# Reordering the recurrent-head loop: a moved row computation, and the block splits dealt differently among the level exponentials

### Which function is being tuned?

```python
proj = h @ w_in[l]
a_q, a_k, a_v, a_z, g_q, g_f, g_i, g_z = jnp.split(proj, offsets, axis=-1)
...
logf = jnp.log(lb + (1.0 - lb) * jax.nn.sigmoid(fr))
k = (1.0 - lb) * jax.nn.sigmoid(-fr)
def step(S, xs):                       # one chunk of tokens of one head
    qn, kn, vn, ln = xs
    b = jnp.cumsum(ln, axis=2)
    inter = jnp.einsum('bhcd,bhde->bhce', qn * jnp.exp(b), S)
    diff = b[:, :, :, None, :] - b[:, :, None, :, :]
    decay = jnp.exp(jnp.where(tril[None, None, :, :, None], diff, -jnp.inf))
    A = jnp.einsum('bhtd,bhtsd,bhsd->bhts', qn, decay, kn)
    intra = jnp.einsum('bhts,bhse->bhte', A, vn)
    k_dec = kn * jnp.exp(b_last[:, :, None, :] - b)
    S_new = jnp.exp(b_last)[..., None] * S + jnp.einsum('bhsd,bhse->bhde', k_dec, vn)
    return S_new, inter + intra
...
o = _rms(o, o_g)                       # per head, over its 128 channels
hg = _hgrn2(...) * jax.nn.silu(g_z)
```

### What does the change do?

The change adds no computation and takes none away; it moves calls in the four lists. On ScalarE, `out_logs(i - 1)` (a logarithm over the sum of squares, and the release of `ps_x`) leaves its place ahead of `forgets(i)` and is joined with `out_rows(i - 1)` (an exponential over the same row), behind `diag(i)`. `keys_turned` and `level_exp` 3 come ahead of `pair_high(second, 5)`, and `level_exp` 4 and 5 ahead of `pair_high(second, 6)`. At a head's start, the gate's softplus and `pair_highs` come ahead of `pair_high(first, 2)`. VectorE follows: `read_pair(second, 0)`, `diff` 4 and `masked` 1 stand ahead of `pair_low(second, 5)`; `masked` 7 behind `pair_low(first, 3)`. TensorE gets five of its small pieces one to two steps earlier.

```diff
@@ TensorE, hg_pairs
-                    pair_product(first, 2, {3: turn_pairs(i - 1), 5: chunk_states(i - 1)})
+                    pair_product(first, 2, {1: turn_pairs(i - 1), 5: chunk_states(i - 1)})
@@
-                pair_product(second, 3, {1: turn_keys(i), 5: level(i, 0)})
-                pair_product(second, 4, {3: level(i, 1), 6: level(i, 2)})
+                pair_product(second, 3, {1: turn_keys(i), 4: level(i, 0)})
+                pair_product(second, 4, {1: level(i, 1), 5: level(i, 2)})
                 pair_product(second, 5, {2: level(i, 3), 6: level(i, 4)})
                 pair_product(second, 6, {3: level(i, 5), 7: level(i, 6)})
@@ ScalarE
-            def out_logs(i):
+            def out_rows(i):
                 act.wait_ge(side_full.sem, side_full.at("hg", i, 3))
                 o.step(fn(ssq_a[:, :], ps_x[:, :], ACT.Ln, scale=1.0 / P, bias=eps_c))
                 o.settle()
                 act.sem_inc(side_free.sem, 1)
-
-            def out_rows(i):
                 fn(ssq_a[:, :], ssq_a[:, :], ACT.Exp, scale=-0.5).then_inc(rms_rows.sem, 1)
@@ ScalarE, hg_pairs
                 if i:
+                    hg_softplus(i - 1, 3, wk[:, 2, :], wk[:, 3, :])
+                    pair_highs(i - 1)
                     pair_high(first, 2)
-                    pair_highs(i - 1)
-                    hg_softplus(i - 1, 3, wk[:, 2, :], wk[:, 3, :])
                     first_form(first)
                     pair_high(first, 3)
@@
                 pair_high(second, 2)
-                if i:
-                    out_logs(i - 1)
                 forgets(i)
@@
                 diag(i)
                 if i:
                     out_rows(i - 1)
+                keys_turned(i)
+                level_exp(i, 3)
                 pair_high(second, 5)
-                level_exp(i, 3)
-                keys_turned(i)
+                level_exp(i, 4)
                 first_corner(second)
+                level_exp(i, 5)
                 pair_high(second, 6)
-                level_exp(i, 4)
-                level_exp(i, 5)
@@ VectorE, hg_pairs
                     masked(i - 1, NLEV - 3)
                     masked(i - 1, NLEV - 2)
+                    z_log(i - 1)
                     pair_lows(i - 1)
                     pair_low(first, 2)
-                    z_log(i - 1)
+                    pair_low(first, 3)
                     masked(i - 1, NLEV - 1)
-                    pair_low(first, 3)
@@
+                    pair_low(second, 0)
                     read_pair(first, 3)
-                    pair_low(second, 0)
@@
                 masked(i, 0)
                 if i:
                     output(i - 1)
+                read_pair(second, 0)
+                diff(i, 4)
+                masked(i, 1)
                 pair_low(second, 5)
-                read_pair(second, 0)
-                masked(i, 1)
-                diff(i, 4)
                 diff(i, 5)
                 masked(i, 2)
                 pair_low(second, 6)
```

More of the change, by code:

```diff
@@ L2315, in hg @@
                 softplus(wk[:, 2, :], ps_p[:, slot("hg", 3), :]).then_inc(gate_soft.sem, 1)
-                out_logs(i)
                 out_rows(i)
```

### What does the profiler show before the change?

How to read it: one execution, slowest core, us unless ns; L and a number is a source line. 1 busy time by engine, 2 the same in 40 slices (tenths; PEclk the granted TensorE clock), 3 DMA queues, 4 the chain that set the end, 5 groups by cost and what they waited for, 6 DMA issues and landing times.

```text
span 1859.5 us, 30136 instructions
## 1 busy us (share of the span) xinstructions
PE 1815.0 (98%) x11014; PEld 1613.4 (87%) x11014; DVE 1468.4 (79%) x2182; ACT 927.8 (50%) x1422; POOL 293.2 (16%) x283
## 2 busy tenths in 40 slices
PE   9999999999999999999999999999999999979999
PEld 8888888888888887887789999999998888958999
DVE  6666678888888877667878777777888888849986
ACT  6543433333333373233546555557666666647333
POOL 3500000000000003443001111101323333301111
PEclk9999999999999999999999999999999999989999
DMA  7344145544444435675346777766565665643442
GB/s 285 113 150 190 68 159 181 174 160 163 179 160 160 177 113 201 244 240 200 132 118 169 189 190 192 190 174 149 142 151 141 155 153 131 176 149 126 155 151 91
DMA packets 80505, 304.07 MB, mean 164 GB/s; under 512 B 8584, under 2 KB 14216, under 8 KB 67728
## 3 DMA queue, kind: packets, MB, share of 16 engines
q1 hardware_dynamic: 66640, 256.49, 39.9%
q0 software_dynamic: 13312, 43.00, 13.0%
q10 hardware_dynamic: 448, 3.17, 0.4%
HBM read 288.44 MB, written 14.18 MB: 163 GB/s over the span
## 4 chain that ended last, share of the span: by engine, by line
PE 80%; DVE 11%; issue 4%; ACT 3%; DMA 1%; DVEq 0%; POOL 0%; ACTq 0%; another core or an unknown queue 0%; POOLq 0%
PE ps_p L923 14%; PE ps_p L925 14%; PE ps_p L924 14%; PE ps_p L1327 5%; PE ps_p L1326 5%; PE ps_p L1328 5%; DVE w_lo L2939 1%; PE ps_o L1088 1%; PE ps_t L1575 1%; PE ps_t L1576 1%; PE ps_t L1574 1%; PE ps_t L1072 1%; DMA act_hi<-block_spill_dram 1%; PE ps_s L1575 1%; PE ps_s L1574 1%
## 5 line engine op out<-in xcount | busy, mean ns | idle before, releaser
L923 PE MATMUL ps_p<-act_hi,w_hi 128*128 128x512 f32 x1232 | 490.1, 398 | 0.3 <-DVE w_lo L2393 0.3
L925 PE MATMUL ps_p<-act_hi,w_lo 128*128 128x512 f32 x1232 | 480.8, 390 | 0.0
L924 PE MATMUL ps_p<-act_lo,w_hi 128*128 128x512 f32 x1232 | 479.9, 390 | 0.0
L1598 ACT ACTIVATE w_hi<-raw 128x2048 fp32r<-128x2048 f32 x88 | 168.4, 1914 | 269.0 <-PE ps_p L925 252.2
L925 PEld LDWEIGHTS ps_p<-act_hi,w_lo 128*128 128x128 f32 x1232 | 231.3, 188 | 50.0
L923 PEld LDWEIGHTS ps_p<-act_hi,w_hi 128*128 128x128 f32 x1232 | 231.5, 188 | 46.3 <-issue 1.2
L924 PEld LDWEIGHTS ps_p<-act_lo,w_hi 128*128 128x128 f32 x1232 | 231.7, 188 | 44.7 <-issue 0.7
L1327 PE MATMUL ps_p<-y_lows,w_hi 128*128 128x256 f32 x832 | 235.6, 283 | 0.0
L2388 DVE TENSOR_TENSOR w_lo<-raw,w_hi 128x2048 fp32r<-128x2048 f32 x86 | 197.3, 2294 | 48.3 <-ACT w_hi L1598 41.5
L2939 DVE TENSOR_TENSOR w_lo<-raw,w_hi 128x1024 fp32r<-128x1024 f32 x118 | 146.8, 1249 | 30.9 <-ACT w_hi L1921 30.1
L1327 PEld LDWEIGHTS ps_p<-y_lows,w_hi 128*128 128x128 f32 x832 | 158.6, 191 | 0.8
(11 more groups left out here) (565 smaller groups left out, 4344.0 us busy)
## 6 DMA issues: line engine op xcount, KB each, us to landing
raw<-wt_dram SPq DMA_DIRECT2D x94, 1024.0 KB, 4.8
raw<-wt_dram SPq DMA_DIRECT2D x124, 512.0 KB, 4.9
mkv<-ada_dram SPq DMA_DIRECT2D x96, 512.0 KB, 4.5
raw<-wt_dram POOLq DMA_DIRECT2D x40, 512.0 KB, 7.3
mkv<-wt_dram POOLq DMA_DIRECT2D x38, 512.0 KB, 6.7
mkv<-wt_dram SPq DMA_DIRECT2D x12, 512.0 KB, 4.9
qkv<-xT_dram SPq DMA_DIRECT2D x16, 256.0 KB, 2.9
spill_dram<-Y SPq DMA_DIRECT2D x16, 256.0 KB, 2.6
```

Of the source, the lines that this page charges most:

```text
L923: mm(o, wh, hi[:, k, 0:n], start=at == 0, stop=False)
L924: mm(o, wh, lo[:, k, 0:n], start=False, stop=False)
L925: last = mm(o, wl, hi[:, k, 0:n], start=False, stop=at == KT - 1)
L1598: fn(w_hi[:, s, :], raw[:, s, :], ACT.Copy).then_inc(w_hi_done, 1)
```

### How fast was the old version?

| | us |
|---|---|
| median of 3 executions | 1861.32 |
| the profiled execution, own time | 1861.32 |
| its span | 1859.5 |
| TensorE busy | 1815.0 (98%) |
| VectorE busy | 1468.4 (79%) |
| ScalarE busy | 927.8 (50%) |
| GpSimd busy | 293.2 (16%) |

### What happened to the run time?

Slower: a run takes 1.6% more time than it did.

The changed kernel takes 1891.26 us (median of 4 executions, 1889.47 to 1892.94); the kernel before, in the same runs, 1861.46 (1860.13 to 1862.52). The ratio is 1.0161, with a 95% interval of 1.0143 to 1.0178: 29.8 us slower, where 19.9 were forecast. 1891 lies inside the range of 1868 to 1892, near its upper end, and outside the 1875 to 1887 of the likeliest case. What came is that case and rival 2 together: the forecast's waits, and a clock that falls at one of them.

The account below looks back on a forecast made before the run. TensorE bounds a head's first half, the other engines, above all VectorE's list, the second. Second halves 11.2 us plus pair starts 8.7, together 19.9 on 1861.32, give 1881 us; 8-in-10 range 1868 to 1892.

Parts of the forecast that it names:

- the likeliest case: Whole kernel: the forecast itself, 19.9 us slower at 1881 us, 1875 to 1887 by its terms' ends; chance 0.63.
- rival 2: Heads 1 to 6: the clock falls in each new wait, 1.3 us each, 7.8 in all, 1889 us; chance 0.12.
- product 5: Second half of a head: VectorE's low part holds this product, which starts at 1353.4 instead of 1352.44, +0.96 us.
- head 0: First head, second half: no logarithm, so no 3.04 us wait, but the same order of splits; given the same 1.6 us.
- the granted clock at full speed throughout: Sign expected in the profile after: TensorE's clock doesn't fall at any wait.
- The bank: Before L1411, heads 1 to 6: `turn_keys` waits 3.04 us for the PSUM bank that the moved logarithm frees; none in the first.
- Most of the 3.04 is absorbed: Second half of a head: VectorE would hold product 5 anyway, so only +0.96 us of the new wait shows there.
- Product 6: Second half of a head: its high part waits on ScalarE behind `level_exp` 5, giving TensorE a new 1.4 us wait.
- The start of a pair: Heads 1 to 6: 0.5 us before L1380 and 0.9 before L1402, with restart 1.45 each, 8.7 in all.
- Rival 1: Only the second halves cost, 11.2 us; the pair starts stay hidden by ScalarE's slack: 1872.5 us; chance 0.16.
- Rival 3: Bank free in time, VectorE's chain starts each of six second halves 0.76 earlier, -4.6 us: 1856.7 us; chance 0.05.
- Rival 4: Whole kernel: gains at levels 4 and the forgets cancel the losses, 1861 us; chance 0.04.

Follow-up runs that it names:

- the filled run: The kernel after, with 20 useless TensorE matmuls ahead of `turn_keys` in heads 1 to 6: 1886.43 us, ratio 1.0137.
- The experiment with only the logarithm and the filled wait: The kernel before, with only the logarithm moved behind `diag` and 20 useless matmuls ahead of `turn_keys` in heads 1 to 6: 1863.51 us, ratio 1.0007.
- the start's own experiment: The kernel before, with only the change's edits at the start of a head's first pair: 1870.6 us, ratio 1.0054.
- the run with the splits alone: The kernel before, with only the change's reordering of the second pair's lists, the logarithm left in its old place: 1878.64 us, ratio 1.0097.

### Why was the prediction right, and where it was not?

**The range.** 1891.26 is inside 1868 to 1892 by 0.7 us, and the slowest of the four executions (1892.94) is not. The range reached so far up because it took in rival 2, at 1889, which had a chance of 0.12. The forecast's own terms, with the ends that it gives for them (1.4 to 2.1 for a second half, 5.4 to 8.7 for the starts), come to 1876.5 to 1884.7, which is narrower than the 1875 to 1887 that it named. So that the time fell within the range is luck in part: the three steps that put the sum off (the clock, product 5 and head 0) all missed to the same side.

**What failed: "the granted clock at full speed throughout".** This is the step behind the likeliest case, and it was wrong in five of six heads. The argument for it was that none of the waits of head 1 is followed by slower matmuls. That was true, but those waits were 0.16 to 0.95 long, and the one that was to come 3.04; the nearest row in length, the 1.99 at L942, was at full clock in this profile and is not in seven of the other twelve. The forecast took one profile's sample of something that differs between executions for a property of the kernel. The clock made the loss 4 to 5 us larger, and rival 2's 1889 lies nearer to the 1891 than the forecast's 1881. Its own size, 1.3 for each head, was too high on average: in head 1 the matmuls go at half pace from 1352.3 to 1355.7, which takes 1.7, but the wait of 0.66 before product 5, which head 5 has and head 1 hasn't, goes into it, and 0.8 to 1.0 is left. (Head for head, against the profile of the filled run, the five heads lose 0.7 to 1.9.) A chance of 0.12 was too low for it.

**What held, step by step.**
- The bank. `turn_keys` waits for the logarithm in heads 1 to 6, 2.73 in head 1, and not in head 0. ScalarE shows the order that the forecast gave it (start, duration):

```profile
1350.01 0.63 ACT L2178 ACTIVATE sq_hi<-wk 128x512 fp32r<-128x512 f32 x1 [0.19 <-DVEq L3248]
1350.55 0.67 ACT L2195 ACTIVATE ssq_a<-ps_x,cols 128x512 f32<-128x512 f32 x1
1351.34 0.63 ACT L2198 ACTIVATE ssq_a<-ssq_a 128x512 f32<-128x512 f32 x1
```

  L2195 follows `diag` by 0.54, as forecast, and L1411 starts 0.77 after it, where 0.86 and 0.05 had been counted.
- "Most of the 3.04 is absorbed." The experiment with only the logarithm and the filled wait bears it out in the old order of the splits: all of it is, to 1.3 us that can't be told from zero.
- Product 5 was mis-sized. In head 5 it starts 1586.52 - 1541.04 = 45.48 after the last level 6, before 42.76 (1352.44 - 1361.85 + 52.17, from the earlier trace rows): +2.7, against 1.45 + 0.96 = 2.4. Its wait for the low part was put at 0.2 or more and is 0.66. From the end of level 0 (1580.41 + 0.60) to product 5 it is 5.51, where the forecast had 5.13 (1348.27 to 1353.4). VectorE's calls between, 5.04 in the forecast, take 5.21 (1581.17 to 1586.38). The second multiplication of `output` is the one that grew, first before, then in head 5 of the kernel after:

```profile
1349.86 0.69 DVE L3333 TENSOR_TENSOR hqd<-hqd,wk 128x512 f32<-128x512 f32 x1
```

```profile
1582.45 0.92 DVE L3327 TENSOR_TENSOR hqd<-hqd,wk 128x512 f32<-128x512 f32 x1
```

  The low part itself became shorter, 1.22 from 1.48. The other 0.2 is in the two signals, 0.16 ahead of the mask and 0.14 behind the low part, where 0.05 and 0.04 had been counted.
- Product 6 waits 1.35, forecast 1.4, and putting its copy back takes that wait away. Level 4's wait is gone. Level 6 waits 1.12, forecast "about 1.5".
- The start of a pair: 1.48 measured alone, 1.45 forecast. Inside it L1380 is right (0.5), and L1402 waits 0.5, not 0.9, so this term is right in size and not in its parts.
- Head 0: +2.2 instead of 1.6, the term that was carried over from head 1 with the least working. With six heads at 3.5 (the filled run) instead of 3.05, the forecast's own terms come to 20.9 + 2.2 = 23.1 where 19.9 stood. The clock in the heads adds 5.1 (26.0 - 20.9), and the fall at L942 adds 1.5 in this profile.

**The other rivals.** Rival 1 (only the second halves pay) falls with the start's own experiment, 9.9 us. Rival 3 (faster) asked for the logarithm to be done by the time TensorE wants the bank; it isn't, by 2.7 us. Rival 4 falls with all of them.

**The rule against the change.** The rows above show a fall at waits of 1.99, 2.24, 2.73 and 2.99, and none at others of 1.99 and 2.73. The Trainium skill, "TensorE: Matmul & The Clock Gate", "Why this matters for your kernels", advises to leave no idle gap of more than about three microseconds between bursts of matmuls. Its direction is borne out here; taken as a bound below which nothing happens, it is not, since most of the waits that cost clock were shorter, and the measurement decides.

### What carries over to other kernels?

When an edit puts a wait of some microseconds in front of TensorE, price two things apart: what the wait delays (nothing measurable for the logarithm alone, as VectorE was later still) and what the clock takes (here about 1 us each time, in most heads but not all), and don't read "the clock doesn't fall" out of one profile. Where another engine's list binds a stretch, a call moved forward there is paid by the one that it passes: the copy for product 6, moved behind two exponentials, cost 11.6 us, where the waits for GpSimd at the levels, which the new order was to remove, were 6.2 in all. A release of a shared bank has to be counted as part of the instruction that makes it; at a place somewhat further up in ScalarE's list the moved logarithm left L1411 without a wait and gained 3.8 us.

### What did the runs show of the hardware that was not expected?

The fall of the granted clock is not tied to the moment at which TensorE starts again. In head 1 of the kernel after TensorE had been at work for about 1.0 us at 2.4 GHz when the pace went to 1.2, in head 4 for 0.6, in the run with the splits alone for 0.7. It then stayed low with TensorE fully busy (3.00 of 3.00 us, clock 0.50). In head 2 the clock had gone down 0.6 before TensorE started again (0.50 in the window from 1407.00 with nothing running), and in head 6 of the run with only the logarithm 0.7 before.

Equal waits go either way: 2.73 in heads 1 and 5 of the kernel after, 2.2 in five of six heads of the run with the splits alone, 1.99 at L942 in seven of 13 profiles. The waits of 2.7 to 3.1 at L1411, in the three profiles that have them unfilled, had a fall in 15 of 18 heads. None of the 57 waits of 1.0 to 1.7 us in the heads, in six of the profiles, had one.

Twenty matmuls of no use in the wait prevented the fall in all six heads, in both kernels in which they were tried, at no cost that the filled run of the moved logarithm shows (0.07%, interval from -0.03 to 0.16%). Why one wait has a fall and its equal has not, the runs leave open.
